# Group-norm products moved behind the dense steps of levels 2 and 3 in a decoder-trunk kernel

**Profiler page.** One profiled execution on the slowest core, in us unless ns is written; L12 is line 12 of the kernel. 1 busy time (PEld: TensorE's weight loads), 2 busy tenths in 40 slices (PEclk: granted clock), 3 DMA queues, 4 the chain that ended last, 5 costly groups with the idle time before them and its releaser, 6 DMA issues.

```text
span 1123.1 us, 35037 instructions
## 1 busy us (share of the span) xinstructions
PE 1078.1 (96%) x15522; PEld 1014.0 (90%) x15522; DVE 711.7 (63%) x1164; ACT 493.9 (44%) x814; POOL 86.5 (8%) x144
## 2 busy tenths in 40 slices
PE   4889999999999999999999999999999999999996
PEld 3878888888888888899999999999999999999996
DVE  5566677686776765469915566777776677722236
ACT  1465354463644534353333343665544545422221
POOL 0002203031130302000000000000000000000000
PEclk9899999999999999999999999999999999999998
DMA  9720202112020302189886642142323333262221
GB/s 324 228 78 5 65 4 65 41 27 65 4 65 7 97 4 60 40 245 237 251 233 184 225 132 92 55 130 84 110 79 95 93 95 95 84 185 85 85 61 76
DMA packets 188271, 117.69 MB, mean 105 GB/s; under 512 B 6709, under 2 KB 180427, under 8 KB 187986
## 3 DMA queue, kind: packets, MB, share of 16 engines
q1 hardware_dynamic: 158341, 100.63, 30.3%
q10 hardware_dynamic: 29788, 14.90, 4.9%
HBM read 108.39 MB, written 7.31 MB: 103 GB/s over the span
## 4 chain that ended last, share of the span: by engine, by line
PE 55%; DVE 2%; ACT 0%; issue 0%; DVEq 0%; ACTq 0%
PE PJ L235 34%; PE BB L235 10%; PE PJ L1718 4%; PE PJ L227 2%; PE BB L1630 1%; PE BB L227 1%; DVE XP L2350 0%; DVE XP L2347 0%; PE BB L1825 0%; PE BB L1614 0%; PE BB L1711 0%; PE BB L1834 0%; PE BB L1637 0%; ACT HR L2004 0%; PE PJ L1730 0%
## 5 line engine op out<-in xcount | busy, mean ns | idle before, releaser
L235 PE MATMUL PJ<-Hh,Wh 128*128 128x260 f32 (+1 forms) x1152 | 249.1, 297 | 3.1 <-DVE Hl L514 2.9
L235 PE MATMUL PJ<-Hl,Wh 128*128 128x260 f32 (+1 forms) x1152 | 233.7, 284 | 0.0
L235 PE MATMUL PJ<-Hh,Wl 128*128 128x260 f32 (+1 forms) x1152 | 232.7, 283 | 0.0
L235 PEld LDWEIGHTS PJ<-Hh,Wh 128*128 128x128 f32 x1152 | 177.1, 189 | 16.5 <-issue 8.3
L2153 DVE TENSOR_TENSOR Wl<-RAW,Wh 128x1024 fp32r<-128x1024 f32 (+2 forms) x101 | 117.0, 1160 | 100.8 <-ACT Wh L1886 97.6
L235 PEld LDWEIGHTS PJ<-Hh,Wl 128*128 128x128 f32 x1152 | 179.4, 189 | 0.0
L235 PEld LDWEIGHTS PJ<-Hl,Wh 128*128 128x128 f32 x1152 | 178.9, 189 | 0.0
L1886 ACT ACTIVATE Wh<-RAW 128x1024 fp32r<-128x1024 f32 (+2 forms) x101 | 101.8, 1008 | 159.0 <-PE PJ L235 130.8
L1401 POOL TENSOR_TENSOR MO<-BP,CST 128x512 f32<-128x512 f32 x40 | 62.1, 1559 | 293.1 <-DVE KP L1264 243.1
L2532 DVE SCALAR_TENSOR_TENSOR ACC<-ACC,CP 128x512 f32<-128x512 f32 x88 | 66.1, 751 | 24.3 <-ACT ACC L2101 22.7
L235 PE MATMUL BB<-Hh,Wh 128*128 128x260 f32 x352 | 71.5, 284 | 0.3 <-PEq L241 0.3
(11 more groups left out here) (423 smaller groups left out, 2154.3 us busy)
## 6 DMA issues: line engine op xcount, KB each, us to landing
RAW<-in_w_in_dram SPq DMA_DIRECT2D x46, 512.0 KB, 5.0
RAW<-in_ffn_up_dram SPq DMA_DIRECT2D x44, 512.0 KB, 3.9
AD<-in_ada_w_dram ACTq DMA_DIRECT2D x21, 512.0 KB, 6.4
RAW<-in_ffn_down_dram SPq DMA_DIRECT2D x16, 512.0 KB, 4.0
AW<-in_ada_w_dram SPq DMA_DIRECT2D x2, 2048.0 KB, 14.1
RAW<-in_w_branch_rwkv_dram SPq DMA_DIRECT2D x8, 512.0 KB, 4.1
RAW<-in_w_out_dram SPq DMA_DIRECT2D x8, 512.0 KB, 4.1
RAW<-in_ada_w_dram ACTq DMA_DIRECT2D x7, 512.0 KB, 4.9
```

What stands on the lines that cost most here:

```text
L235: mm = pe.matmul(out[:, b, 0:nb[b]], w[:, slot, kw, :], x[:, kx, c0:c0 + nb[b]], start=first and w is Wh and x is xh, stop=last and w is Wl)
```

**Starting point.**

| What | before |
|---|---|
| time, median of 3 runs | 1124.55 us (1122.11 to 1126.63) |
| span of the profiled execution | 1123.1 us |
| TensorE matmul busy | 1078.1 us, 96% of the span |
| TensorE weight load busy | 1014.0 us, 90% |
| VectorE busy | 711.7 us, 63% |
| ScalarE busy | 493.9 us, 44% |
| GpSimd busy | 86.5 us, 8% |
| mean granted TensorE clock | 0.992 |

**Task.**

```python
def token_mixer(h, shift_prev, wkv_prev, pool_prev, pos0, l, p):
    proj = jnp.einsum('btd,de->bte', h, w_in)
    ...
    r, k, v, wl, al, gl = jnp.split(xs, splits, axis=-1)
    ...
    y, S_new = rwkv7_recurrence(wkv_prev.astype(jnp.float32), r_h, hs(decay), k_h, v_h, kk_h, hs(a))
    mu = jnp.mean(y, axis=-1, keepdims=True)
    var = jnp.mean(jnp.square(y - mu), axis=-1, keepdims=True)
    y = ((y - mu) * lax.rsqrt(var + GN_EPS)).reshape(B, T, D_RWKV) * p['gn_w'][l] + p['gn_b'][l]
    ...
    y_rwkv = (y * g) @ p['w_branch_rwkv'][l]
```

**Change tried.** On TensorE, `center(c - 1)` moves from the end of level 1 to behind the dense steps of level 2, and `variance(c - 1)` from the end of level 2 to behind the dense steps of level 3. On VectorE, `group_floor(c - 1)` moves from behind the TT copy of level 2 to behind the TT copy of level 3.

```diff
@@ TensorE, slot(c)
                         dense(2 if lv == 3 else 3)
+                        if lv == 2 and prv:
+                            center(c - 1, nxt)
+                        if lv == 3 and prv:
+                            variance(c - 1)
                         pe.wait_ge(S("xi"), LEVELS * c + lv + 1)
                         pe.wait_ge(S("tt"), LEVELS * c + lv)
@@
                         mm.then_inc(S("mm_tt"), 1)
-                        if lv == 1 and prv:
-                            center(c - 1, nxt)
-                        if lv == 2 and prv:
-                            variance(c - 1)
                         if lv == 4 and nxt:
                             ss(c + 1)
                         if lv in (3, LEVELS - 1):
                             dense(1)
```

**Forecast.** The prediction took TensorE's instruction order to bound the kernel: 2.0 us of delay at the end of level 3 in seven slots, 14 us, on 1124.5 made 1138.5 us. It predicted 1138 us, range 1130 to 1144.

**Effect.** New time over old: 1.0156, so slower.

The changed kernel took 1142.44 us, the median of 4 runs (1140.93 to 1143.03); the kernel before took 1125.17 us beside it (1122.11 to 1126.63). The ratio is 1.0156, 95% interval 1.0135 to 1.0176: 17.3 us slower.

The account below looks back on a forecast made before the run.

Parts of the forecast that it names:

- TensorE's order sets the time: In the slots: TensorE sets the pace, so the change is worth what it takes from or adds to TensorE's instruction order.
- the idle behind the centring products: Behind the copy batch of level 1: 0.36 us of TensorE idle, of which a move spares at best about 0.3 per pair.
- The second half: First batch of level 3: ScalarE's later chain and TI copy start it about 241.6 us, as before, so the saving is lost.
- The wait for the floor: Dense step at the end of level 3: TensorE resumes about 247.1 us instead of 245.02, some 2.0 us later.
- Seven times 2.0 us: Whole kernel: products in seven of eight slots, 2.0 us each, add 14 us to 1124.5, giving 1138.5 us.
- The way to a time that is not slower: Later batches already wait on VectorE and ScalarE, giving back 2 us: about 1120 us; faster 0.04, within half a per cent 0.07.

**Why the prediction was right, and where it was short.**

The main cause of the slowdown is one wait. The group floor, a VectorE operation of 0.69 us, frees the accumulator into which the dense step at the end of level 3 writes. The change put it on VectorE behind the TT copy of level 3, the eviction that ends the level, which itself stands behind the key shift, so TensorE stands still for up to 1.61 us in each of seven slots, 11.2 us in all. Two runs show it from both sides. With the floor moved alone and all four products left in place the kernel took 1144.5 us (before: 1124.3 beside it). With all products moved and only the floor put ahead of the key shift, where VectorE was idle, it took 1128.2 us.

- That TensorE's order sets the time was right: its busy time stayed within half a microsecond, and 17.5 us of delay in the slots became 17.3 us of time. Nothing later in a slot gave the delay back.
- The prediction had the idle behind the centring products spared, about 0.3 us, and lost again because ScalarE's work on the centred values delays its copy of TI, an operand of the first batch of level 3. That came out right in sum and wrong in its first half. The 0.36 us of idle moved along with the products: 0.37 us in the new place. What the move bought was only 0.07 us at the copy batch of level 2, the products that follow that level's dense steps. The second half held: the first batch of level 3 waited 0.71 us for TI and started 0.05 us later against its slot than before. With the centring products moved alone the kernel took 1130.1 us: the variance products, left behind, then waited up to 0.9 us in each of seven slots, 6.0 us in all.
- The wait for the floor, estimated to delay the step by 2.0 us, delayed it by 2.2 us in the slot that was read. TensorE came 0.5 us later to the step, because the variance products now lie ahead of it, and waited 1.61 us there; with the floor moved alone it came on time and waited 2.08 us. The prediction took the TT copy to stay where it was, and it did (0.05 us later against its slot), so the mechanism was right and not only the size.
- Seven times 2.0 us made 14 us; 17.3 were measured. In five of the seven slots the sum was right on the average: they grew by 10.0 us together, between 1.3 and 2.4 each. The other two grew by 3.8 us each, for reasons that were not in the sum. In slot 1 the wait was followed by a stretch at about half the full clock (0.53 granted), which cost 1.5 us. In slot 4 one VectorE product took 3.11 us instead of 0.66, and TensorE waited 1.6 us for what followed it. This is read in one execution; whether the other three had the same two events isn't shown. The slow product and what ran beside it (start, duration, engine, line):

```profile
288.58 3.11 DVE L1243 TENSOR_TENSOR BV<-SM,VX 128x512 f32<-128x512 f32 x1
288.62 2.53 POOL L1401 TENSOR_TENSOR MO<-BP,CST 128x512 f32<-128x512 f32 x2
```

- Why that product was slow stays open. GpSimd's first masked copies ran beside it, as the second line shows, but they ran beside it in slot 3 as well, where it took 0.66 us. It was slow in slot 4 of all three kernels with the centring products moved (3.11, 1.72 and 1.72 us) and in none of the three without (0.67), so it isn't a matter of the floor.
- The parts of the change don't add up to its loss. The floor moved alone cost 20.2 us and all products with the floor ahead of the key shift 3.9, but the whole change 17.3: the variance products fill 0.5 us of what would be waiting, and the half clock followed one wait and not four. With the floor and the variance products moved and the centring products left in place the loss was 10.1 us, as the first batch of level 3 then started 0.7 us earlier against its slot and the line to the floor with it; its profiled execution had neither the half clock behind a wait nor the slow product.
- The way to a time that is not slower, later batches absorbing the wait, did not come: behind the wait every batch that was compared kept its delay (8.42 us at the step, 8.39 at the next batch).

**What to carry to other kernels.**

Before an operation is moved, look for the semaphore that it raises and who waits on it first: here four products moved by one level cost 4 us as long as the floor stood ahead of the key shift, and one small VectorE operation put behind the TT copy cost the other 13 or 14. An operation that frees a buffer belongs in the first idle time of its engine after its input is there, ahead of work that waits for something else; the 1.96 us of idle ahead of the key shift took the whole floor of 0.69 us. Idle time beside an instruction need not be saved by moving it: check whether the idle comes with the instruction.

**What the runs showed of the hardware that was not expected.**

A wait of TensorE can cost more than itself. The windows view of the changed kernel behind the wait for the floor in slot 1 (bounds, length; busy time of PE, PEld, DVE, ACT and POOL with counts; granted TensorE clock; DMA share; GB/s):

```profile
152.80:156.10 3.30, 3.30 (x16) 3.30 (x17) 1.30 (x2) 0.00 (x0) 0.00 (x0) 0.53 0.00 0
```

The granted clock was 0.53 over this stretch, near its lower level of 1.2 GHz. Just before it TensorE had waited 1.61 us and had run one dense step and one batch; from that step to the next copy batch slot 1 took 5.44 us, where slot 3 took 3.91. In the kernel with the floor moved alone TensorE waited 2.08 us in six slots and 1.50 in the last; four of these seven waits were followed by such a stretch, and from the step to the next copy batch those slots took 5.36 to 5.38 us instead of 3.92. With seven waits of at most 1.61 us one was followed by it in the changed kernel, and none in the profiled execution of the kernel with the variance products and the floor moved and the centring products left in place. The Trainium skill, in "TensorE: Matmul & The Clock Gate", section "What's actually happening", says that the full clock is what activity earns and that the throttled state is the default; the trace agrees so far that the half clock came behind waits. That the wait causes the fall was not tested apart from the kernels above.

Behind the centring products, which have 512 columns, the weights of the next batch of 64x64 products start about 0.3 us after the last product's start, wherever the pair stands: 0.31 us before (L777 at 236.10, the weights at 236.41), 0.33 us after (245.25 and 245.58).
